# Gating the branch outputs on VectorE straight from PSUM, in place of ScalarE copies and GpSimd operations

**Profile.** The page is one execution under the profiler, slowest core; times in us unless marked ns, Lnnn a source line. Parts: engine busy times, 40 slices in busy tenths (PEclk is TensorE's granted clock), DMA queues, the critical chain, the costliest instruction groups (busy, mean ns, idle before and its releaser), DMA issues.

```text
span 628.0 us, 8527 instructions; the slowest of 8 cores (621.2 to 628.0 us)
## 1 busy us (share of the span) xinstructions
PE 585.9 (93%) x3300; PEld 517.2 (82%) x3300; DVE 438.9 (70%) x534; ACT 381.7 (61%) x476; POOL 105.8 (17%) x82
## 2 busy tenths in 40 slices
PE   2778989898999999999999999999999999988994
PEld 2567979888899989898989898989989898766883
DVE  3998875575675756656574757566665759999994
ACT  5647675465554755565565748564746567667784
POOL 3855910010100000000000000000000002255011
PEclk9899989999999999999999999999999999999998
DMA  8997683848373847585665749584847479999982
GB/s 244 326 285 233 121 278 89 263 112 241 112 240 118 252 128 240 131 239 147 205 187 166 247 110 273 197 246 120 253 145 236 157 238 332 298 337 309 306 303 67
DMA packets 41528, 133.93 MB, mean 213 GB/s; under 512 B 5072, under 2 KB 9616, under 8 KB 41360
## 3 DMA queue, kind: packets, MB, share of 16 engines
q1 hardware_dynamic: 41488, 133.39, 69.5%
HBM read 132.27 MB, written 1.10 MB: 212 GB/s over the span
## 4 chain that ended last, share of the span: by engine, by line
PE 60%; DVE 16%; DMA 9%; ACT 6%; issue 4%; POOL 3%; SPq 1%; ACTq 0%; DVEq 0%
PE ps L719 29%; DVE w_lo L554 9%; PE ps L672 8%; PE ps L674 8%; PE ps L673 8%; DMA raw<-weights_in 7%; PE ps L759 3%; ACT w_hi L550 2%; DMA x_land<-x_t_in 2%; DVE x_lo L1103 2%; POOL u_scaled L1354 1%; POOL mixed L1356 1%; PE ps L813 1%; PE ps L773 1%; DVE kv_row L1175 1%
## 5 line engine op out<-in xcount | busy, mean ns | idle before, releaser
L554 DVE TENSOR_TENSOR w_lo<-raw,w_hi 128x1024 fp32r<-128x1024 f32 x198 | 250.4, 1296 | 53.8 <-ACT w_hi L550 51.2
L550 ACT ACTIVATE w_hi<-raw 128x1024 fp32r<-128x1024 f32 x198 | 204.6, 1055 | 65.1 <-DMA raw<-weights_in 50.2
L672 PE MATMUL ps<-w_hi,x_hi 128*128 128x512 f32 x256 | 103.7, 405 | 17.2 <-DVE w_lo L554 17.1
L719 PE MATMUL ps<-x_hi,w_hi 128*128 128x320 f32 x512 | 118.2, 312 | 0.8 <-DVE w_lo L554 0.8
L719 PE MATMUL ps<-x_lo,w_hi 128*128 128x320 f32 x512 | 116.7, 309 | 0.0
L719 PE MATMUL ps<-x_hi,w_lo 128*128 128x320 f32 x512 | 116.7, 309 | 0.0
L674 PE MATMUL ps<-w_hi,x_lo 128*128 128x512 f32 x256 | 101.5, 396 | 0.0
L673 PE MATMUL ps<-w_lo,x_hi 128*128 128x512 f32 x256 | 101.4, 396 | 0.0
L719 PEld LDWEIGHTS ps<-x_hi,w_hi 128*128 128x128 f32 x512 | 85.7, 189 | 2.3 <-DVE w_lo L554 1.0
L719 PEld LDWEIGHTS ps<-x_lo,w_hi 128*128 128x128 f32 x512 | 85.8, 188 | 0.0
L719 PEld LDWEIGHTS ps<-x_hi,w_lo 128*128 128x128 f32 x512 | 85.7, 188 | 0.0
(11 more groups left out here) (143 smaller groups left out, 811.6 us busy)
## 6 DMA issues: line engine op xcount, KB each, us to landing
raw<-weights_in SPq DMA_DIRECT2D x198, 512.0 KB, 6.1
raw_late<-weights_in SPq DMA_DIRECT2D x30, 512.0 KB, 6.9
x_land<-x_t_in SPq DMA_DIRECT2D x10, 512.0 KB, 7.6
bias_b<-ext_rows SPq DMA_DIRECT2D x16, 128.0 KB, 3.7
bias_a<-ext_rows SPq DMA_DIRECT2D x16, 128.0 KB, 3.5
residual<-x_own_in SPq DMA_DIRECT2D x1, 1024.0 KB, 13.9
out<-y SPq DMA_DIRECT2D x4, 256.0 KB, 3.2
z_t<-final_gain_in SPq DMA_DIRECT2D x2, 256.0 KB, 8.0
```

The costliest lines, as they stand in the source:

```text
L550: nc.scalar.activation(w_hi[:, g % SPLIT], raw_piece(g), ACT.Copy).then_inc(hi_ready, 1)
L554: nc.vector.tensor_tensor(w_lo[:, g % SPLIT], raw_piece(g), w_hi[:, g % SPLIT].bitcast(F32), ALU.subtract).then_inc(lo_ready, 1)
L672: nc.tensor.matmul(out_ap, s_hi, m_hi, start=first, stop=False)
L719: mm = nc.tensor.matmul(ps[:, KV_BANK + h, :HALF_CTX], w[:, g % SPLIT, cols], x[:, kt, h * HALF_CTX:(h + 1) * HALF_CTX], start=(kt == 0 an ...
```

**Old kernel.**

| what | before |
|---|---|
| median time, 2 runs | 629.48 us (627.17 to 631.78) |
| the profiled execution's time; span of its slowest core | 629.79 us; 628.0 us |
| spans of the other cores | 621.2 to 625.6 us |
| granted TensorE clock, all cores | 0.990 to 0.995 |
| busy: PE, DVE, ACT, POOL | 585.9, 438.9, 381.7, 105.8 us |
| w_lo split (DVE, L554) of raw, over the whole kernel, mean | 1.296 us |
| the same in 545 to 628 us, mean | 1.451 us |
| starts of two w_hi splits that wait for PE | 584.71, 586.07 us |
| DVE subtraction out of PSUM, 128x512 (mix_lo) | 680 ns |
| ACT copy u_copy out of PSUM, 128x512 | 593 ns |
| POOL u_scaled and mixed, 128x512, mean | 2.193, 2.124 us |
| DMA share and rate in 545 to 560 us | 0.99, 322 GB/s |
| DMA share and rate in 600 to 610 us | 1.00, 352 GB/s |

**Task.**

```
h = rmsnorm(x, norm_gain)
q_a, k_a, v_a, z_a, q_b, k_b, v_b, z_b, g_a, g_b = split(h @ w_in)
att_a = chunked_relbias_attention(q_a, k_a, v_a, rel_bias_a)
u_a   = (silu(z_a) * att_a) @ w_branch_a          # 1024 -> 2048
att_b = sliding_window_sink_gqa(q_b, k_b, v_b, t5_bias, sinks_b)
u_b   = (silu(z_b) * att_b) @ w_branch_b          # 1024 -> 2048
mixed = sigmoid(g_a) * u_a + sigmoid(g_b) * u_b
out   = rmsnorm(x + mixed @ w_out, final_gain)    # 2048 -> 2048
```

**Modification.** The eight ACT copies of finished blocks, the buffer u_copy and the twelve POOL operations are left out. DVE reads each block out of PSUM and multiplies it by the gates, and for branch A also does the addition. The bank comes free (u_taken) with the DVE multiplication. In DVE's order the new work stands behind the split of the piece three ahead of the block's last one.

```diff
-        u_copy = sb("u_copy", [P, 2, HALF], where=here)
...
@@ ACT @@
                 elif name == "u_out":
-                    u = s[1]
-                    act.wait_ge(piece_used, AT_BRANCH + (u + 1) * BR_PIECES)
-                    if u >= 2:
-                        act.wait_ge(u_gated, u - 1)
-                    nc.scalar.activation(u_copy[:, u % 2], ps[:, U_BANKS[u % 2]], ACT.Copy).then_inc(u_taken, 1)
+                    pass
@@ DVE @@
+                elif name == "u_out":
+                    u = s[1]
+                    r = u % OUT_BLOCKS
+                    dve.wait_ge(piece_used, AT_BRANCH + (u + 1) * BR_PIECES)
+                    dve.wait_ge(group_taken, len(GROUPS))
+                    if u < OUT_BLOCKS:
+                        nc.vector.tensor_tensor(mixed[:, r], ps[:, U_BANKS[u % 2]], sig[:, B, r], ALU.mult)\
+                            .then_inc(u_taken, 1)
+                    else:
+                        nc.vector.tensor_tensor(u_scaled[:, :], ps[:, U_BANKS[u % 2]], sig[:, A, r], ALU.mult)\
+                            .then_inc(u_taken, 1)
+                        dve.wait_ge(u_taken, u + 1)
+                        nc.vector.tensor_tensor(mixed[:, r], mixed[:, r], u_scaled[:, :], ALU.add).then_inc(mixed_ready, 1)
@@ POOL @@
-            pool.wait_ge(group_taken, len(GROUPS))
-            for u in range(2 * OUT_BLOCKS):
-                r = u % OUT_BLOCKS
-                pool.wait_ge(u_taken, u + 1)
-                if u < OUT_BLOCKS:
-                    nc.gpsimd.tensor_tensor(mixed[:, r], u_copy[:, u % 2], sig[:, B, r], ALU.mult).then_inc(u_gated, 1)
-                else:
-                    nc.gpsimd.tensor_tensor(u_scaled[:, :], u_copy[:, u % 2], sig[:, A, r], ALU.mult).then_inc(u_gated, 1)
-                    pool.wait_ge(u_gated, u + 1)
-                    nc.gpsimd.tensor_tensor(mixed[:, r], mixed[:, r], u_scaled[:, :], ALU.add).then_inc(mixed_ready, 1)
```

More of the change, by code:

```diff
@@ L501, in build @@
         u_taken = sem("u_taken")
-        u_gated = sem("u_gated")
         mixed_ready = sem("mixed_ready")
```

**Outcome.** Change in run time: -0.73%.

The changed kernel takes 625.5 us (median of 20 runs), the kernel before 631.78 us (19 runs beside them). The ratio is 0.9927, 95% interval 0.9905 to 0.9949: 0.7% less, 4.6 us. In some executions the cores of one die have a lower granted clock and take longer, so the ratio is taken from the other executions alone (the two medians, over all, lie 6.3 us apart), and as cores 2 and 3 were such cores in the profiled execution of the changed kernel, single stretches are read from core 7.

What follows compares the result with a forecast made beforehand. The prediction took DVE to set the A blocks' pace once freed of POOL, and PE the B blocks'. From 629.5 us it took 3.6 (A blocks) and 0.7 (B blocks), added 1 (DMA): about 626 us, range 622.5 to 629.5.

Steps and rivals of the forecast that it cites:

- The stretching of the splits: DVE's splits beside POOL, last ninth of the kernel: a block's two POOL operations cost DVE some 2.1 us.
- The pace of the A blocks: Four A blocks: DVE would set about 6.5 us a block instead of 7.4, gaining 3.6 us.
- The chain: A blocks: waits run through POOL, 2.31 us scaling and 2.13 us adding between copy and transposes; costs 1.3 us.
- The sum: Whole kernel: 629.5 - 3.6 - 0.7 + 1 = about 626 us.
- The B blocks: B blocks run at PE's pace; 0.6 us of DVE replaces about 1 us of stretching, worth at most 1 us together.
- DMA giving back 1 us: Weight loads: DMA, 0.98 busy at 320 GB/s, lets buffers drain sooner, taking 1 us off the gain.
- The way to the other side: Near the end: DMA already the true limit, gain becomes weight waits, additions delay splits; about 631 us, no own chance.

**Why the prediction was right in its range and low in its size.**

Some words for what follows: a split is VectorE's subtraction that makes the low part w_lo of a 128x1024 piece of weights. The stage of the branch products has four B blocks and then four A blocks, each of four pieces. The fixed stretch reaches from VectorE's last kv_row, just ahead of the first finished B block, to its last y, near the end of the kernel. It took 96.9 us in the kernel before on every core, and 91.8 us in the changed kernel, the mean of six cores.

**Main cause.** The kernel became 4.6 us faster (ratio 0.9927, 0.9905 to 0.9949) because GpSimd stopped stretching VectorE's weight splits in stages where VectorE is busy nearly all the time. Each 128x512 fp32 operation of GpSimd costs VectorE 1.1 us: with twelve such operations put back into the changed kernel, on data that nobody uses, the kernel took 635.93 us, ratio 1.0101, and the fixed stretch 102.97 us instead of 91.8. Twelve times 1.1 us were taken away, and 8 x 0.60 + 4 x 0.73 = 7.7 us of VectorE's own work were added: 13.2 - 7.7 = 5.5 us. The three parts of the stretch up to the last mix_lo, VectorE's subtraction for the last A block, lost 5.4 us.

**How the two engines get in each other's way.** Single rows of the kernel before, core 7, at the first B block:
```profile
526.31 1.21 DVE L554 TENSOR_TENSOR w_lo<-raw_late,w_hi 128x1024 fp32r<-128x1024 f32 x1
526.66 2.02 POOL L1352 TENSOR_TENSOR mixed<-u_copy,sig 128x512 f32<-128x512 f32 x1 [37.73 <-ACT u_copy L1047]
527.50 2.26 DVE L554 TENSOR_TENSOR w_lo<-raw_late,w_hi 128x1024 fp32r<-128x1024 f32 x1
```
GpSimd's operation starts while a split runs, and ends 1.16 us after that split (528.68 against 527.52). The next split ends 1.08 us after GpSimd's operation (529.76). So it is with all twelve operations on all eight cores: 1.12 to 1.17 us, and 1.08 or 1.09 us. Each engine's work looks as if it began only when the other's had ended. GpSimd's recorded time is therefore mostly a matter of where in a split it starts: 1.30 us for the multiplication that came 0.14 us before a split's end, 2.0 to 2.3 us for most, while the price to VectorE stays near 1.1 us. The Trainium skill, SBUF — State Buffer, section "Who interferes with whom", says that a VectorE instruction with two SBUF inputs contends with a GpSimd instruction that reads SBUF, and that the port pair which the two share is an exclusive lock. Both inputs of the split, and of GpSimd's operations, lie in SBUF, and the rows above agree with that rule.

**The stretching of the splits: right.** The prediction took 2.1 us for what a block's two GpSimd operations cost VectorE. It is 2.2 us.

**The pace of the A blocks: right.** The prediction held that DVE, freed of GpSimd, would set 6.5 us a block instead of 7.4 by adding up splits, a multiplication, mix_lo and an addition. The block recurs after 6.47 us. The four blocks gave 3.4 us (0.85 each), where the prediction had 3.6.

**The chain named the wrong cost.** The prediction began with GpSimd's two operations in the chain of waits, 4.4 us of 7.4, and called 1.3 us the price of that chain. With the transposes of each A block two pieces later in the kernel before, GpSimd left the chain and the ratio was 0.9992 (0.9974 to 1.0010). The loop through GpSimd and DVE's own row of work were about equally long, and opening the loop alone won nothing. Whether fewer or shorter splits would have helped with GpSimd still in the loop was not tried. The sum came from DVE's work, so this error did not enter it.

**The B blocks: the term that was mis-sized.** The prediction said that they run at PE's pace and that the change is worth 0.7 us there, at most 1. It was worth 2.0: each GpSimd multiplication was replaced by 0.6 us of DVE for 1.1 us of stretching, four times, in stretches where DVE hardly ever pauses. DVE's timeline of the kernel before, core 7, while the first two B blocks are gated:
```profile
522.57 0.82 DVE L1175 TENSOR_TENSOR kv_row<-ps,r_row 128x640 f32<-128x640 f32 x1
523.31 2.35 DVE L554 TENSOR_TENSOR w_lo<-raw,w_hi 128x1024 fp32r<-128x1024 f32 x2
525.57 0.82 DVE L1110 TENSOR_TENSOR p_lo<-ps,p_hi 128x640 fp32r<-128x640 f32 x1
526.31 4.59 DVE L554 TENSOR_TENSOR w_lo<-raw_late,w_hi 128x1024 fp32r<-128x1024 f32 x3
530.82 0.81 DVE L1110 TENSOR_TENSOR v_lo<-ps,v_hi 128x640 fp32r<-128x640 f32 x1
531.55 3.45 DVE L554 TENSOR_TENSOR w_lo<-raw_late,w_hi 128x1024 fp32r<-128x1024 f32 x2
```
Every instruction starts when the one before ends, and two groups of splits are 1.1 us too long (4.59 for three, 3.45 for two). In the first part of the stretch, from kv_row to z_t (the last gating of an attention result), with two of the four operations, VectorE gained 1.02 us (13.49 to 12.47). The other two are in the next part, which shrank by 1.84 us, one A block's 0.85 among it; there VectorE pauses for 1.33 us in both kernels and for 0.15 us more in the kernel before. PE's rate of 1.36 us a piece, which the prediction read in a later stretch, would let the eight pieces of the first part pass in 10.9 us if PE did nothing else. VectorE needed 13.5: 8 x 1.13 us for their splits, 3 x 0.74 us for attention work among them (kv_row, p_lo and v_lo above) and 2 x 1.1 us of stretching.

**DMA giving back 1 us: nearly right.** The faster stages drain the weight buffers, and ACT waits for weights near the end, which it did not do in the kernel before. With half of each of the last 32 loads left out, the fixed stretch shrank from a mean of 91.8 us to 91.05: DMA gives back 0.7 us on average, 1.4 at most.

**The sum.** Predicted gain 3.6 + 0.7 - 1 = 3.3 us, which the forecast rounded to 3.5. Within the fixed stretch 5.2 us were won (96.9 to 91.75), and 4.6 us by the ratio of whole times, whose interval reaches from 3.2 to 6.0 us. Of the 1.9 us between 3.3 and 5.2 the B blocks make 1.3 and DMA 0.3, the A blocks take back 0.2, and 0.5 us lie between the last mix_lo and the first y (22.77 us before, 22.27 us with the halved loads, core 7), where no run separates a cause. That 626.0 came so near to the measured 625.5 us is in part luck: by the ratio the kernel before stands at about 630.1 us, 0.6 above the 629.5 from which the sum started. The way to the other side, that DMA would be the true limit, did not come about: it took 0.7 us of the 5.9 that the stretch loses with the halved loads (96.9 to 91.05).

**What to carry to other kernels.**

- Where DVE is busy nearly all the time, price a GpSimd operation by what it costs DVE's neighbours, not only by its own latency. Here one 128x512 fp32 operation on GpSimd cost DVE 1.1 us, and the same addition on DVE itself 0.7 us.
- The chain of waits shows one path; where another engine has no idle time, its row of work can be just as long, and freeing the path alone won nothing here (ratio 0.9992). Compare the length of the same instruction beside and without the suspected neighbour, here three splits in 5.65 and in 3.49 us.
- A clock inside the kernel, from one marked instruction to another, agreed to 0.04 us between cores whose whole spans differed by 7 us. Choose marks that the edit does not move.

**What was not expected of the hardware.**

- The price of a GpSimd operation to DVE was the same to a few hundredths of a us whether it multiplied or added, on live data or for a result that nobody uses, and wherever in a split it began: 1.10 us for one multiplication beside three splits (4.59 against 3.49), 1.09 us for one addition, 6.53 us for six operations, both kinds among them.
- On core 7 the DMA engines moved 344 GB/s at a share of 1.02 in 560 to 575 us of the changed kernel, against 320 GB/s at 0.98 before. A share near 1 was thus no sign that the rate was at its limit.
